# Attention stage: the next group's projection spread over the query blocks, and scores issued by pairs of heads

**Profiler page.** The page is one execution under the profiler, slowest core; times in us unless marked ns, Lnnn a source line. Parts: engine busy times, 40 slices in busy tenths (PEclk is TensorE's granted clock), DMA queues, the critical chain, the costliest instruction groups (busy, mean ns, idle before and its releaser), DMA issues.

```text
span 5392.6 us, 72153 instructions
## 1 busy us (share of the span) xinstructions
PE 4717.8 (87%) x28910; PEld 3012.9 (56%) x28910; DVE 2664.5 (49%) x4577; ACT 1230.9 (23%) x2249; POOL 765.6 (14%) x942
## 2 busy tenths in 40 slices
PE   6987888889989989999879943799887999999998
PEld 3555734444478634455445522789744555556687
DVE  2347853441178512376566578355542444423465
ACT  2112413340011011111010155223212444301230
POOL 0004410000000000111000048556200000000000
PEclk8989998889999999999989966899999999999999
DMA  3312141012122220344203255434311100022122
GB/s 143 102 57 97 45 160 57 32 40 94 62 71 79 82 74 31 105 153 160 74 27 105 89 182 179 134 107 112 91 37 55 35 36 28 16 88 77 69 84 78
DMA packets 152502, 451.24 MB, mean 84 GB/s; under 512 B 73200, under 2 KB 73456, under 8 KB 130800
## 3 DMA queue, kind: packets, MB, share of 16 engines
q1 hardware_dynamic: 128464, 350.91, 19.2%
q0 software_dynamic: 22848, 92.29, 5.0%
q10 hardware_dynamic: 864, 3.47, 0.2%
HBM read 377.42 MB, written 69.21 MB: 83 GB/s over the span
## 4 chain that ended last, share of the span: by engine, by line
PE 58%; issue 10%; DVE 9%; POOLq 7%; PEld 7%; DMA 3%; ACT 2%; POOL 2%; DVEq 1%; PEldq 0%; ACTq 0%; SPq 0%
PE psum L386 49%; PEld psum L386 6%; POOLq L2820 3%; POOLq L2818 2%; PE psum L648 1%; DVE sbuf L1091 1%; PE psum L1275 1%; PE psum L2378 1%; PE psum L2379 1%; DMA sbuf<-w_side 1%; DVE sbuf L663 1%; PE psum L2350 1%; DVE sbuf L2525 1%; PE psum L1246 1%; PE psum L1029 1%
## 5 line engine op out<-in xcount | busy, mean ns | idle before, releaser
L386 PE MATMUL psum<-sbuf 128*128 128x512 f32 (+3 forms) x10256 | 3311.9, 483 | 203.6 <-DVE sbuf L1584 52.4
L386 PEld LDWEIGHTS psum<-sbuf 128*128 128x128 f32 (+1 forms) x10256 | 1938.1, 191 | 1536.9 <-issue 1203.3
L3420 PE MATMUL psum<-sbuf 64*64 64x64 f32 (+1 forms) x10752 | 428.9, 239 | 27.7 <-SPq L3329 17.3
L3420 PEld LDWEIGHTS psum<-sbuf 64*64 64x64 f32 x10752 | 415.4, 139 | 43.7 <-SPq L3329 18.7
L598 DVE CUSTOM_DVE_ANT_0 sbuf<-sbuf 128x1024 f32<-128x1024 f32 x160 | 210.7, 1317 | 44.0 <-DMA sbuf<-w_side 28.5
L1596 DVE SCALAR_TENSOR_TENSOR sbuf<-psum,sbuf 128x256 f32<-128x256 f32 (+2 forms) x288 | 125.8, 480 | 193.1 <-PE psum L386 188.4
L3015 PE MATMUL psum<-sbuf 64*128 64x512 f32 (+2 forms) x192 | 84.9, 697 | 146.6 <-ACT sbuf L3089 66.5
L3545 ACT ACTIVATE sbuf<-psum 128x256 f32<-128x256 f32 (+3 forms) x384 | 128.5, 368 | 366.5 <-PE psum L3420 304.4
L631 ACT ACTIVATE sbuf<-sbuf 128x512 f32<-128x512 f32 (+1 forms) x114 | 52.9, 552 | 619.0 <-DVEq L3719 601.8
L588 POOL DMA_DIRECT2D sbuf<-w_side x128 | 68.4, 535 | 858.0 <-DVE sbuf L598 857.3
L2819 POOL TENSOR_TENSOR sbuf<-sbuf 96x30 f32<-96x30 f32 (+14 forms) x240 | 138.1, 575 | 52.2 <-issue 19.2
(11 more groups left out here) (310 smaller groups left out, 5248.6 us busy)
## 6 DMA issues: line engine op xcount, KB each, us to landing
sbuf<-w_side POOLq DMA_DIRECT2D x128, 512.0 KB, 3.8
sbuf<-w_sgu_uz SPq DMA_DIRECT2D x32, 1088.0 KB, 5.1
sbuf<-terms SPq DMA_DIRECT2D x115, 256.0 KB, 2.8
sbuf<-w_up SPq DMA_DIRECT2D x22, 1024.0 KB, 4.9
sbuf<-w_merge SPq DMA_DIRECT2D x8, 2560.0 KB, 9.0
sbuf<-w_mla_head SPq DMA_DIRECT2D x16, 1152.0 KB, 5.1
sbuf<-w_sgu_v SPq DMA_DIRECT2D x8, 2048.0 KB, 7.8
sbuf<-w_sgu_out SPq DMA_DIRECT2D x8, 2048.0 KB, 8.5
```

Of the source, the lines that this page charges most:

```text
L386: last = nc.tensor.matmul(out, w, x, start=(n == 0), stop=(n == len(pairs) - 1))
L3420: last = t.matmul(out[hs], lhs[hs], rhs[hs], start=start, stop=stop)
```

**Timings so far.**

| what | value |
|---|---|
| time, median of 3 | 5411.77 us (5393.13 to 5415.97) |
| the profiled execution's own time | 5394.4 us |
| its span | 5392.6 us |
| TensorE (PE) busy | 4717.8 us, 87% |
| VectorE (DVE) busy | 2664.5 us, 49% |
| ScalarE (ACT) busy | 1230.9 us, 23% |
| GpSimd (POOL) busy | 765.6 us, 14% |
| mean granted TensorE clock | 0.935 of full speed |
| TensorE's share of the chain that ended last | 58% |
| first and last scores of the attention stage | 894.0 and 1180.9 us |

**Reference program.**

```python
q, k, v = h @ Wq, h @ Wk, h @ Wv            # h: 512 x 1024, 16 / 4 / 4 heads of 64
kc, vc  = h_ctx @ Wk, h_ctx @ Wv            # h_ctx: 256 x 1024
q, k = axial_rope(q), axial_rope(k)
...
s_win = einsum('bnqkgd,bnjkd->bnkgqj', qb, kb) * scale     # keys j within +-128 of the query
s_ctx = einsum('bnqkgd,bckd->bnkgqc', qb, kc) * scale      # 256 context keys
s_win = where(valid, s_win, -inf)
p = softmax(concatenate([s_win, s_ctx, s_sink], -1))
y = p_win @ v_band + p_ctx @ vc
```

**Patch.** The projection of group g+1 is issued in four parts, part n in query block n of group g, all of them in bank 7; each part but the first waits until ScalarE has copied the one before out. ScalarE copies a part out ahead of the block's transposed tiles. The swaps of the next group move to the head of the last block, ahead of its transposes. Scores are issued for two heads together: the two window products, in the lower and the upper 64 rows, then the two context products; the second pair of a block comes after the third transposed tile, where before the third and the fourth head came after the second and the third tile. The first scores of a group wait for all three rotations. The weight slot is released when the projection has been issued rather than after the next group's first scores.

```diff
--- before.py
+++ after.py
@@ -1213,40 +1213,41 @@
     def tensor(self, pe):
         t, c = self.nc.tensor, self.chip
 
-        def project(g):
-            self.w.landed(pe, g // 2, g % 2)
+        def project(g, n, bank):
+
+            if n == 0:
+                self.w.landed(pe, g // 2, g % 2)
             w = self.w.view(g % 2, KD, 384)
+            first = (256, 0, P, 256)[n]
+            out, h = (c.bank(bank), self.h_lat) if n < 3 else (c.bank(bank, TC), self.h_ctx)
+            products(self.nc, out, [(w[:, k, first:first + P], h[:, k]) for k in range(KD)]).then_inc(self.projected, 1)
+
+        def swaps(g):
             if g > 0:
                 pe.wait_ge(self.masked, 16 * g)
                 pe.wait_ge(self.ctx_out, 16 * g)
-            products(self.nc, c.bank(0), [(w[:, k, 256:384], self.h_lat[:, k]) for k in range(KD)]).then_inc(self.projected, 1)
-            for m in range(2):
-                products(self.nc, c.bank(1 + m), [(w[:, k, P * m:P * m + P], self.h_lat[:, k]) for k in range(KD)]
-                         ).then_inc(self.projected, 1)
-            products(self.nc, c.bank(3, TC), [(w[:, k, 256:384], self.h_ctx[:, k]) for k in range(KD)]).then_inc(self.projected, 1)
-
-        def swaps(g):
             for n in range(3):
                 pe.wait_ge(self.copied, 3 * g + n + 1)
                 t.matmul(c.bank(n), self.swap, self.raw[n], start=True, stop=True).then_inc(self.swapped, 1)
 
-        def scores(g, n, heads):
+        def scores(g, n, m):
             a, width = self.window(n)
-            for h in heads:
-                half = slice(64 * (h % 2), 64 * (h % 2) + 64)
-                if n == 0 and h == 0:
-                    pe.wait_ge(self.rotated, 3 * g + 2)
-                    pe.wait_ge(self.context_in, g + 1)
-                elif n == 0 and h == 1:
-                    pe.wait_ge(self.rotated, 3 * g + 3)
-                else:
-                    pe.wait_ge(self.masked, 16 * g + 4 * n + h - 1)
-                    pe.wait_ge(self.ctx_out, 16 * g + 4 * n + h - 1)
-                q = self.q[h // 2][half, P * n:P * n + P]
-                t.matmul(c.bank(2 * (h % 2), width), q, self.k[half, TC + a:TC + a + width], start=True, stop=True)
-                t.matmul(c.bank(2 * (h % 2) + 1, TC), q, self.k[half, 0:TC], start=True, stop=True).then_inc(self.scored, 1)
-
-        project(0)
+            if n == 0 and m == 0:
+                pe.wait_ge(self.rotated, 3 * g + 3)
+                pe.wait_ge(self.context_in, g + 1)
+            else:
+                pe.wait_ge(self.masked, 16 * g + 4 * n + 2 * m)
+                pe.wait_ge(self.ctx_out, 16 * g + 4 * n + 2 * m)
+            q = [self.q[m][64 * e:64 * e + 64, P * n:P * n + P] for e in range(2)]
+            k = [self.k[64 * e:64 * e + 64] for e in range(2)]
+            for e in range(2):
+                t.matmul(c.bank(2 * e, width), q[e], k[e][:, TC + a:TC + a + width], start=True, stop=True)
+            for e in range(2):
+                t.matmul(c.bank(2 * e + 1, TC), q[e], k[e][:, 0:TC], start=True, stop=True).then_inc(self.scored, 1)
+
+        for n in range(4):
+            project(0, n, n)
+        pe.drain().then_inc(self.w.used(0), 1)
         pe.wait_ge(self.wv_in, 16)
         for m in range(NT):
             h, at = (self.h_ctx, m * P) if m < 2 else (self.h_lat, (m - 2) * P)
@@ -1256,13 +1257,21 @@
         pe.wait_ge(self.tables_in, 32)
         swaps(0)
         for g in range(KV):
-            scores(g, 0, range(4))
-            pe.drain().then_inc(self.w.used(g % 2), 1)
+            for m in range(2):
+                scores(g, 0, m)
+            if g + 1 == KV:
+                pe.drain().then_inc(self.w.used(g % 2), 1)
             for n in range(4):
                 if n < 3:
-                    scores(g, n + 1, (0, 1))
+                    scores(g, n + 1, 0)
                 elif g + 1 < KV:
-                    project(g + 1)
+                    swaps(g + 1)
+                if g + 1 < KV:
+                    if n > 0:
+                        pe.wait_ge(self.copied, 3 * g + n + 3)
+                    project(g + 1, n, 7)
+                    if n == 3 and g + 2 < KV:
+                        pe.drain().then_inc(self.w.used((g + 1) % 2), 1)
                 pe.wait_ge(self.normed, 4 * g + n + 1)
                 if g == 0 and n == 0:
                     pe.wait_ge(self.values_out, 1)
@@ -1274,10 +1283,8 @@
                     for h in range(4):
                         last = t.transpose(c.bank(4 + x % 2, P, P * h), self.s[n % 2][:, h, P * j:P * j + P], c.const("ident"))
                     last.then_inc(self.turned, 1)
-                    if n < 3 and j in (1, 2):
-                        scores(g, n + 1, (j + 1,))
-                if n == 3 and g + 1 < KV:
-                    swaps(g + 1)
+                    if n < 3 and j == 2:
+                        scores(g, n + 1, 1)
                 if g + n > 0:
                     pe.wait_ge(self.out, 4 * g + n)
                 for j, tile in enumerate(self.key_tiles(n)):
@@ -1294,12 +1301,12 @@
         act.dma_start(self.mask, c.dram["win_mask"]).then_inc(self.tables_in, 16)
         act.dma_start(self.wv.rearrange("p k m -> p (k m)"), c.dram["w_att_v"]).then_inc(self.wv_in, 16)
 
-        def copies(g):
-            for n in range(3):
-                act.wait_ge(self.projected, 4 * g + n + 1)
-                a.activation(self.raw[n], c.bank(n), ACT.Copy).then_inc(self.copied, 1)
-            act.wait_ge(self.projected, 4 * g + 4)
-            a.activation(self.k[:, 0:TC], c.bank(3, TC), ACT.Copy).then_inc(self.context_in, 1)
+        def copies(g, n, bank):
+            act.wait_ge(self.projected, 4 * g + n + 1)
+            if n < 3:
+                a.activation(self.raw[n], c.bank(bank), ACT.Copy).then_inc(self.copied, 1)
+            else:
+                a.activation(self.k[:, 0:TC], c.bank(bank, TC), ACT.Copy).then_inc(self.context_in, 1)
 
         def context(g, n, heads):
 
@@ -1308,7 +1315,8 @@
                 act.wait_ge(self.scored, 16 * g + 4 * n + h + 1)
                 a.activation(self.s[n % 2][:, h, width:width + TC], c.bank(2 * (h % 2) + 1, TC), ACT.Copy).then_inc(self.ctx_out, 1)
 
-        copies(0)
+        for n in range(4):
+            copies(0, n, n)
         act.wait_ge(self.values, 1)
         a.activation(self.v[:, 0:4], c.psum[:, 4:6].rearrange("p b (m e) -> p (b m) e", e=KV * DH), ACT.Copy)
         a.activation(self.v[:, 4:6], c.bank(6).rearrange("p (m e) -> p m e", e=KV * DH), ACT.Copy).then_inc(self.values_out, 1)
@@ -1324,14 +1332,14 @@
                                  ).then_inc(self.exped, 1)
                 if n < 3:
                     context(g, n + 1, (0, 1))
-                elif g + 1 < KV:
-                    copies(g + 1)
+                if g + 1 < KV:
+                    copies(g + 1, n, 7)
                 done = sum([4, 5, 5, 4][:n])
                 for j in range(len(self.key_tiles(n))):
                     act.wait_ge(self.turned, self.PT_PER * g + done + j + 1)
                     a.activation(self.pt[:, j], c.bank(4 + (done + j) % 2), ACT.Copy).then_inc(self.pt_out, 1)
-                    if n < 3 and j in (1, 2):
-                        context(g, n + 1, (j + 1,))
+                    if n < 3 and j == 2:
+                        context(g, n + 1, (2, 3))
 
     def gpsimd(self, pool):
         pool.wait_ge(self.tables_in, 32)
```

**After the run.** Run time went down by 1.1%.

The changed kernel takes 5341.38 us, the median of four executions (5339.45 to 5344.87), against 5404.88 us for the kernel before in the same comparison: a ratio of 0.9888 with a 95% interval of 0.9874 to 0.9903, or about 60 us less (63.5 by the two medians). The forecast was 5369 us, 42 us less than the median of 5411.77 us that stood then, with 5345 as the lower end of its range; a fourth execution of the kernel before has since moved that median to 5404.88, so 7 us of the distance between 5369 and 5341 are the starting point's. On another chip the changed kernel took 5351.09 us against 5405.24, a ratio of 0.9901 (0.9884 to 0.9917).

The account below looks back on a forecast made before the run. TensorE is on the attention chain for most of a group; 17 us of waits and slow clock plus 3 from pairs, less 5, nets 15 in three groups; the last loses 3: -42 us, 5369 us, range 5345 to 5396.

Parts of the forecast that it names:

- waiting taken away: Attention stage, TensorE's waits for the normalization (8 us a group) and around the rotation (2) go: 30 us over three groups.
- half clock taken away: Attention stage, TensorE's running at half clock after waits mostly goes: 7 us a group, 21 us over three groups.
- TensorE's work saved by the pairs: Attention scores, issuing heads by pairs shortens TensorE's work: 3 us a group, 9 us over three groups.
- waiting given back: Attention groups, first scores' and pairs' waits cost 3 us a group, copies of transposed tiles 2: -15 us over three.
- the last group: Last attention group, no projection to fill in and its scores come later: 3 us lost.
- A group of 81.7 us has 8 us of waiting for the normalization and 2 to 3 us around the rotation, and 10 us a group go.: Attention groups, a quarter of the projection put into each wait removes most waiting: 8 + 2 us a group.
- The middle blocks become bound by TensorE.: Middle blocks of a group, 11.20 us with about 4 us of waiting: 6.8 us of projection makes TensorE the bound.
- The half clock costs 7 us a group.: Attention groups, TensorE at half clock after waits, eight transposes 1.97 us against 1.09: an estimated 7 us a group.
- The pairs of heads save 3 us a group, 5 us are given back.: Attention scores, pairs save 3 us a group; waits for rotations and masks cost 3, copies of transposed tiles 2.
- The value products alternate between halves and are faster than the context scores, so pairs will be.: Attention products, value products alternating array halves take 0.15 us, context scores 0.33: pairing heads may save 3 us a group.
- The last group loses 3 us.: Last attention group, without projection to fill in and with later scores, gets 3 us longer.
- The way to a slower kernel that was named: Query blocks, longer softmax chain sets each block, 6.8 us comes on top four times a group: about 5430 us; slower 0.04.

**Why the gain was larger than predicted.**

The main cause of the 60 us is that TensorE's waits in the query blocks were filled with the next group's projection, which removed two losses: the waiting, and the half clock at which TensorE ran after it. With the projection split and the swaps early, but the scores as before, the kernel took 0.9904 of the time before, 52 us (39 to 65). In the middle group TensorE was then idle for 1.07 us instead of 10.36, and the same work took 60.21 us instead of 71.32, at a granted clock of 1.00 instead of 0.86. By the traces this kernel's attention stage, from the first swaps to the last block, is 53 us shorter than before and the changed kernel's 57 us, so the pairs of heads bring about 4 us. The swaps moved ahead of the last block's transposes are a part of the split's gain: put back behind them, they cost 14 us over three groups by the traces, and 8.6 us by the medians. The split without them and without the pairs was not run.

The terms of the forecast, each over three groups, beside what the traces of the kernel before, of the split with early swaps and of the changed kernel give:

| term | forecast | traces |
|---|---|---|
| waiting taken away | 30 us | 24.0 us |
| half clock taken away | 21 us | 27.9 us |
| TensorE's work saved by the pairs | 9 us | 14.5 us |
| waiting given back | -15 us | -11.1 us |
| the last group | -3 us | +1.0 us |
| sum | 42 us | 56 us |

- *A group of 81.7 us has 8 us of waiting for the normalization and 2 to 3 us around the rotation, and 10 us a group go.* Right in the first two groups, where the waiting fell by 10.0 and 9.3 us with the split and the early swaps. In the third it fell by 4.7 us only, as the block that opens the last group has no projection to fill it and waits for 4.8 us.
- *The middle blocks become bound by TensorE.* Right. In the changed kernel the chain goes from each piece of projection (7.09 us) to the transposes with only ScalarE's copies between, and the wait for the normalization fell from 34.0 to 18.4 us over the stage, 16.1 of them in the last group. Two figures of that step were off: the block of 11.20 us had 2.6 us of waiting in it (TensorE is busy for 8.63 us) and not about 4, and a projection of 24.30 us split as 2:2:2:1 gives parts of 6.9 us and not 6.8.
- *The half clock costs 7 us a group.* This is the step that failed, by size: it is 9.3 us a group on average, and 5.2, 11.1 and 11.6 us one by one (the third counts a moved piece of projection at 7.1 us, an estimate from the pieces beside it). The estimate named one block's transposes, 1.97 against 1.09 us. But the slow stretch holds more than the transposes that open it: a head's scores take 1.58 + 0.85 us there and 0.84 + 0.43 us at full clock, and the value products were slow too, 43.9 us over the stage against 35.8 after. The granted clocks of the groups, 0.89, 0.86 and 0.83, would have given it: busy time x (1 - clock) is 7.6, 10.0 and 12.1 us, 29.7 in all against the 27.9 measured. That the clock counts on the critical path was tested by itself: the kernel before with 11 to 12 us a group of useless products in its waits ran 0.9958 of its time, 23 us faster.
- *The pairs of heads save 3 us a group, 5 us are given back.* This step failed too, by size and in its sign: 2 us a group to be lost were 1.1 us gained. In the middle group the two sides cancel: pairing saves 3.8 us of TensorE's work (60.21 to 56.38) and brings 4.0 us of waits (1.07 to 5.07), as a pair at the head of a group waits for two masks. In the first and the third group it gains 2.7 and 0.8 us; 7.0 of the 14.5 us of work lie in the first, where a part is clock (0.95 and 0.97). The pairs without the split and the early swaps saved 7.2 us of work in the middle group and no time, 1.0008. By the times, what they add to the split isn't resolved: 0.9888 against 0.9904, with intervals that overlap.
- *The value products alternate between halves and are faster than the context scores, so pairs will be.* The comparison misled: the first two heads of each block were neighbours before and ran side by side already, and a mean over slow and fast stretches hid it. Two neighbouring heads took 1.28 us, as long as one alone. Issuing the four products of a pair head by head left the time at 0.9889.
- *The last group loses 3 us.* It didn't. From its first transposes to those of its last block it took 1189.40 - 1149.84 = 39.6 us before and 1135.33 - 1096.77 = 38.6 us after. A block there lasts 12.3 to 13.3 us, where it was 14.8, 11.2 and 13.5. The second pair, a tile later, costs it nothing in sum.

The sum by the traces: between the first transposes of the first and of the last group it was 243.39 us and is 181.07 us, 62.3 us less. The first group's opening block has a piece of projection in it now and starts its transposes 6.4 us later after its swaps (24.6 against 18.2 us). With 1 us from the last group that makes 57 us of the 60; it is more than the table's sum because the moved piece, counted there at 7.1 us, makes the opening only 6.4 us longer. So the three groups brought 56 us where the forecast had 45. Of the 14 to 15 us between the forecast's sum and the measured one, the half clock has 7, the pairs with what they give back 9 and the last group 4, and the waiting takes 6 back. (The forecast's 5369 us stood on a median of 5411.77 us for the kernel before; with 5404.88 it would have been 5363.)

The way to a slower kernel that was named, that the softmax would set each block and the projection come on top of it, did not happen. A middle block lasts 13.9 to 14.6 us, less than the 11.2 plus 6.8 us of that case. The 5430 us given for it don't follow from these figures alone: four pieces of 6.8 us for the one of 24.30 make a group 2.9 us longer, some 9 us in three groups.

By the Trainium skill, page "TensorE: Matmul & The Clock Gate", Part 1, the engine's clock has two states, 1.2 and 2.4 GHz, and the low one is what it falls back to when it isn't busy. The trace agrees: after the waits of 4.5 us the same eight transposes took 1.97 us, and 1.03 us where products ran up to them.

What stays open: the times resolve neither what the pairs add (0.9888 against 0.9904) nor what the early swaps do (5359.73 against 5351.09 us); about 4 and 14 us are readings of one trace each. The changed kernel itself was measured at 0.9888 and, on another chip, at 0.9901, which is 60 and 54 us.

**What to carry to other kernels.**

Where TensorE waits in short gaps, price the gap twice: its length, and the half clock of what follows, read from busy time x (1 - granted clock) of the whole stretch and not from the first instructions behind the wait; here that gave 7.6, 10.0 and 12.1 us where 5.2, 11.1 and 11.6 were won. Independent work that another stage of the loop needs, put into those gaps through a free PSUM bank, removes both; here, with the swaps moved forward, it brought 52 us, and even useless products brought 23 us. A saving of TensorE's work in a stretch where it waits for the softmax brought nothing here, and the clock sank with it: the pairs alone saved 7 us of work in the middle group and the clock went from 0.86 to 0.81.

**What the runs showed of the hardware.**

More work made the kernel faster: 12 fills of four products, 3.64 us each at full clock, turned 5390 into 5366 us. How slow the transposes behind a wait are isn't told by its length alone: in the kernel before, after 2.57 us of waiting in each case, the same eight took 1.09, 1.49 and 1.73 us.

Moving the rotation under the last block has a price that the forecast didn't have. GpSimd's multiplications slow VectorE's normalization beside them, as the timeline of the changed kernel shows:

```profile
951.81 3.91 POOL L1350 TENSOR_TENSOR sbuf<-sbuf 128x512 f32<-128x512 f32 x3 [55.51 <-PE psum L1231]
```

```profile
951.84 1.52 DVE L1402 TENSOR_SCALAR sbuf<-sbuf 128x512 f32<-128x512 f32 x1
953.29 1.22 DVE L1397 TENSOR_TENSOR sbuf<-sbuf 128x1 f32<-128x1 f32 x1
...
954.82 1.18 DVE L1402 TENSOR_SCALAR sbuf<-sbuf 128x512 f32<-128x512 f32 x1
...
956.38 0.49 DVE L1402 TENSOR_SCALAR sbuf<-sbuf 128x512 f32<-128x512 f32 x1
```

The same instruction takes 1.52 and 1.18 us while GpSimd works and 0.49 us once it has ended at 955.72, and an addition of one element a partition takes 1.22 instead of 0.15 us. That is 2.8 us of VectorE's time (1.03 + 1.07 + 0.69), and it lies on the chain of waits. A part of this price was paid before, in the rotation itself: beside GpSimd its three additions took 1.74, 1.00 and 0.69 us, and in the groups behind the first they take 0.69 us each now.

By the Trainium skill, page "SBUF — State Buffer", the summary's row on VectorE and GpSimd together, where VectorE is in a two-port mode, or has two SBUF inputs while GpSimd's instruction reads SBUF, the second of the two to issue blocks until the first has finished. The trace agrees in size: a normalization step grew by 1.03 us and the addition, which has two SBUF inputs, by 1.07 us, near the length of one GpSimd multiplication (3.91 / 3 = 1.3 us).
